# Another beginning and another seam into the last stage of a hybrid attention and pooling encoder block

**Profiler page.** How to read it: one execution, slowest core, us unless ns; L and a number is a source line. 1 busy time by engine, 2 the same in 40 slices (tenths; PEclk the granted TensorE clock), 3 DMA queues, 4 the chain that set the end, 5 groups by cost and what they waited for, 6 DMA issues and landing times.

```text
span 1504.7 us, 23533 instructions; the slowest of 8 cores (1464.7 to 1504.7 us)
## 1 busy us (share of the span) xinstructions
PE 1350.7 (90%) x7724; PEld 670.1 (45%) x7872; DVE 788.5 (52%) x1182; ACT 599.6 (40%) x825; POOL 303.1 (20%) x236
## 2 busy tenths in 40 slices
PE   0869999899999999699999977979999999999995
PEld 0334444444555554355555543434444444444442
DVE  1434554454555554354556565655665665664633
ACT  2225555554543333233233331224444444444444
POOL 0100111111023213000000013333242423242410
PEclk9969999999999999899999997989999999999998
DMA  9825866665687677977465185557586757564621
GB/s 226 202 64 120 191 171 176 172 176 134 140 157 155 125 148 125 144 140 149 83 140 120 36 183 131 108 151 177 149 181 150 172 148 170 158 163 125 173 105 81
DMA packets 196852, 218.98 MB, mean 146 GB/s; under 512 B 85318, under 2 KB 134207, under 8 KB 195584
## 3 DMA queue, kind: packets, MB, share of 16 engines
q1 hardware_dynamic: 155664, 141.99, 36.7%
q0 software_dynamic: 28896, 41.68, 18.7%
q10 hardware_dynamic: 12176, 33.82, 7.1%
HBM read 208.19 MB, written 50.94 MB: 172 GB/s over the span
## 4 chain that ended last, share of the span: by engine, by line
PE 69%; DMA 13%; DVE 6%; SPq 6%; issue 4%; ACT 2%; DVEq 0%; ACTq 0%; POOL 0%; POOLq 0%
PE p_pj L823 11%; PE p_pj L831 8%; PE p_od L958 5%; PE p_st L978 5%; PE p_pj L842 4%; PE p_st L823 4%; PE p_pj L839 4%; PE p_st L938 3%; PE p_st L1000 3%; PE p_pj L978 3%; PE p_st L989 2%; SPq L620 2%; PE p_od L978 2%; DMA d_scr<-s_odb 2%; DMA s_masks<-pd_scr 2%
## 5 line engine op out<-in xcount | busy, mean ns | idle before, releaser
L1130 ACT ACTIVATE s_psb<-p_st 128x1024 bf16<-128x1024 f32 x192 | 182.8, 985 | 287.9 <-PE p_st L938 167.4
L831 PE MATMUL p_pj<-s_xnb,s_ws 128*128 128x320 bf16 (+3 forms) x1003 | 165.7, 315 | 0.2
L823 PE MATMUL p_pj<-s_ws,s_xnb 128*128 128x512 bf16 x664 | 159.2, 382 | 4.4 <-issue 1.8
L1582 POOL TENSOR_TENSOR s_merged<-s_mg 128x512 bf16<-128x512 f32 x64 | 86.6, 1354 | 259.7 <-DVE s_mg L1408 259.7
L1357 DVE TENSOR_TENSOR s_pmb<-s_psb,s_masks 128x1024 bf16<-128x1024 bf16 x128 | 89.5, 699 | 88.4 <-ACT s_psb L1130 64.9
L1365 DVE COPY s_odb<-p_od 128x1024 f32<-128x1024 f32 x96 | 117.1, 1219 | 35.0 <-DMA d_scr<-s_odb 31.6
L958 PE MATMUL p_od<-s_pmb,s_va 128*128 128x256 bf16 (+2 forms) x960 | 104.9, 252 | 26.1 <-DVE s_odb L1365 21.2
L1592 POOL TENSOR_TENSOR s_o<-s_o,s_o 128x512 f32<-128x512 f32 x60 | 98.3, 1638 | 142.9 <-DMA s_o<-o_scr 138.3
L1550 POOL TENSOR_SCALAR s_ws<-s_stg,s_gain 128x512 bf16<-128x512 f32 x48 | 75.4, 1580 | 254.7 <-DMA s_stg<-w_in 254.7
L831 PEld LDWEIGHTS p_pj<-s_xnb,s_ws 128*128 128x128 bf16 x1008 | 92.2, 97 | 70.9 <-issue 0.3
L1263 DVE TENSOR_TENSOR s_kb<-p_pj,s_rb 128x320 bf16<-128x320 f32 (+3 forms) x126 | 65.0, 528 | 75.5 <-PE p_pj L831 74.4
(11 more groups left out here) (195 smaller groups left out, 1999.6 us busy)
## 6 DMA issues: line engine op xcount, KB each, us to landing
o_scr<-s_odb SPq DMA_DIRECT2D x192, 128.0 KB
s_o<-o_scr SPq DMA_DIRECT2D x90, 256.0 KB, 6.4
s_rowb<-x ACTq DMA_DIRECT2D x39, 512.0 KB, 10.5
s_xt<-x_nat SPq DMA_DIRECT2D x32, 512.0 KB, 6.8
s_xnb<-x_res POOLq DMA_DIRECT2D x12, 1280.0 KB, 13.8
s_xres<-x SPq DMA_DIRECT2D x28, 512.0 KB, 5.6
out<-s_xres SPq DMA_DIRECT2D x28, 512.0 KB, 3.1
s_stg<-w_in ACTq DMA_DIRECT2D x12, 1024.0 KB, 12.8
```

Of the source, the lines that this page charges most:

```text
L823: ins = PE.matmul(out, lhsT=xtokens(S, t, dc), rhs=w[:, 2, dc, :] if kind == "v" else wai[:, dc, :], start=(dc == 0), stop=(dc == 7))
L831: ins = PE.matmul(out[:, 0:n], lhsT=w[:, 0, dc, 128 * p:128 * p + 128], rhs=x[:, dc, c0:c0 + n], start=(dc == 0), stop=(dc == 7))
L1130: ACT.activation(out=psb[n % 2][:, :, 0:m], in_=st_of(u, half)[:, :, 0:m], func=AF.Exp, scale=0.125).then_inc(sem("exp"), 1)
```

**Timings so far.**

- median of 3 runs: 1503.22 us (1499.53 to 1508.78)
- the profiled execution's own time: 1506.63 us
- its span, slowest core: 1504.7 us (the cores: 1464.7 to 1504.7)
- TensorE matmul busy: 1350.7 us, 90%
- VectorE, ScalarE, GpSimd busy: 788.5, 599.6, 303.1 us
- moved in the first three fortieths of the span (37.6 us each): at 226, 202 and 64 GB/s

**Reference program.**

```python
h = rmsnorm(x, norm_gain)                       # x (4, 8192, 1024) f32
a_in, a_gate, q, k, v, b_gp, g_logits = split(h @ w_in)   # 512, 512, 1536, 1536, 1536, 512, 2048 columns
# branch A: centred mean of 2/4/8/16 tokens minus the token, per group of 128 channels
y_a = ((pool(a_in) @ w_pool) * pool_scale * silu(a_gate)) @ w_proj_a
# branch B: 3 groups of 8 heads of 64, 129 keys at strides 1, 4, 16 around each query
for g, dil in enumerate((1, 4, 16)):
    s_g = q_g . k_g[pos + dil * (-64..64)] / 8 + bias_g       # relative-position bias
    out_g, den_g = exp(s_g) @ v_g, sum(exp(s_g))
y_b = ((sum_g out_g) / (sum_g den_g) * silu(b_gp)) @ w_proj_b
merged = sigmoid(gA) * y_a + sigmoid(gB) * y_b
out = rmsnorm(x + merged @ w_out, final_gain)
```

**Change tried.** In the beginning the bias table and the one-hot table are loaded first, then one packed tensor of the column constants in place of four small ones, then weights in the order of their use. V of the first block is projected over five banks in two halves of the contraction, each as soon as its half of inputs and weights is there. ScalarE computes the mask rows first and issues their trip through DRAM itself; the squares of the first rows follow. Inputs of the second block and the pooling weights wait for the fifth weight load. In the seam the denominator rows have 16 partitions of 256 elements, are spilled before the sums and are waited for by a semaphore of their own; one gate group more is left until after the last values; the third sums' tiles of block 0 and the output weights change places, so that the output weights are loaded once block 0's sums have been used. In the last stage block 0 takes two first branches ahead, and the inputs of later blocks are asked for and normed earlier.

```diff
+    spread = [("rb", 2)] if S == 1 and p == 0 else []
+    return [("v", S, t) for t in vtiles(S, p)] + spread + [("k", S, p, i) for i in range(len(kparts(S)))]
...
     if now == 0 and p == 0:
-        out += [("wf", kc) for kc in range(8)]
-    if now == 0 and p < 2:
-        out += [("u", 0, t) for t in ((0, 1, 2), (3, 4))[p]]
+        out += [("q", S, p)] + [("wf", kc) for kc in range(8)]
+    if now == 0 and p == 1:
+        out += [("u", 0, t) for t in range(5)]
     if S == NSTEP:
-        out.append(AHEAD[2 * p + 1])
+        out += AHEAD[2 * p + 1:2 * p + 2] if p < 3 else []
     else:
         if group_of(S) == 0:
             out += [("u", S, t) for t in vtiles(S, p)]
-        out.append(("q", S, p))
+        if now or p:
+            out.append(("q", S, p))
...
+def first_branch(c, oc):
+
+    if c == 0 and oc < 2:
+        return (0, 1) if oc == 0 else ()
+    return (oc,) if c < 8 else ()
+
+
+FIRST_V = [("v", 0, t) for t in range(5)]
+
+
 def prologue():
 
-    out = [("v", 0, t) for t in range(5)] + [("rb", 0), ("rb", 1)]
+    out = [("rb", 0), ("rb", 1)]
     out += [("k", 0, p, i) for p in range(4) for i in range(2)] + [("q", 0, p) for p in range(4)]
-    return out + [("fl", 0, p) for p in range(4)] + [("rb", 2)]
+    return out + [("fl", 0, p) for p in range(4)]
...
+    cst = small("cst", [128, 30], F32)
+    gain, bg_f, ps_f, valid = cst[:, 0:8], cst[:, 8:24], cst[:, 24:28], cst[:, 28:30]
...
-    dr = [at(f"dr{i}", o, [8, T], F32) for i, o in enumerate((RB, QB, QB + 2048))]
-    sel = at("sel", PSB, [8, T], F32)
-    obx = [[at(f"ox{p}{g}", o, [128, T], F32) for g, o in enumerate(row)]
-           for p, row in enumerate(((VB + 8704, VB + 10752, VB + 12800), (VB + 14848, QB + 4096, QB + 6144)))]
+    dr = [at(f"dr{i}", VB + 13824 + 1024 * i, [16, 256], F32) for i in range(3)]
+    sel = at("sel", PSB, [16, 2 * T], F32)
+    obx = [[at(f"ox{p}{g}", XB + 6144 * p + 2048 * g, [128, T], F32) for g in range(3)] for p in range(2)]
...
+    LOADW = {(8, 2): "AG", (12, 1): "GA1", (13, 1): "GB0", (14, 1): "BG", (15, 1): "GA0", (16, 1): "GB1",
+             (17, 1): "PAB0", (18, 1): "PAB1"}
...
-                SP.dma_start(out=os_d.ap()[g, p, 64 * j:64 * j + 64, o:o + 512],
-                             in_=odb[k][64 * j:64 * j + 64, j, :]).then_inc(sem(("spl", k)), 16)
...
-                SP.dma_start(out=dst, in_=row).then_inc(sem(("spl", k)), 16)
+                SP.dma_start(out=dst, in_=row).then_inc(sem(("spd", k)), 16)
+            for j in range(2):
+                SP.dma_start(out=os_d.ap()[g, p, 64 * j:64 * j + 64, o:o + 512],
+                             in_=odb[k][64 * j:64 * j + 64, j, :]).then_inc(sem(("spl", k)), 16)
...
-            src = ds_d.ap()[g].rearrange("(h n) -> h n", h=8)
-            SP.dma_start(out=dr[g][:, :], in_=src[:, 0:512]).then_inc(sem("dr" if g < 2 else "dr2"), 16)
+            for k in range(2):
+                sp.wait_ge(("spd", k), 32 * (32, 32, 48)[g])
+            src = bass.AP(ds_d, 32768 * g, [[4096, 8], [256, 2], [1, 256]])
+            SP.dma_start(out=dr[g][:, :], in_=src).then_inc(sem("dr" if g < 2 else "dr2"), 16)
 
         def denominators_in():
 
-            sp.wait_ge(*K.at["rp", 3])
...
-        SP.dma_start(out=gain[:, :], in_=ng_d.ap().rearrange("(dc p) -> p dc", p=128), allow_slow_non_contiguous=True).then_inc(sem("cgain"), 16)
-        SP.dma_start(out=identf[:, :], in_=ident_d.ap()).then_inc(sem("cident"), 16)
-        weights0(0)
-        weights0(1)
         SP.dma_start(out=rb_aug[0:32, :], in_=rb_d.ap()).then_inc(sem("cbias"), 16)
         SP.dma_start(out=onehot[0:33, :], in_=onehot_d.ap()).then_inc(sem("cbias"), 16)
-        SP.dma_start(out=valid[:, :], in_=valid_d.ap()).then_inc(sem("cvalid"), 16)
+        SP.dma_start(out=cst[:, :], in_=cst_d.ap()).then_inc(sem("cgain"), 16)
+        weights0(0)
+        SP.dma_start(out=identf[:, :], in_=ident_d.ap()).then_inc(sem("cident"), 16)
         SP.dma_start(out=anti, in_=anti_d.ap()).then_inc(sem("cident"), 16)
-        for n in range(2, 6):
+        for n in range(1, 6):
             weights0(n)
-        sp.wait_ge("pvx", 3)
-        for g in range(3):
-            mask_out(g)
-        mask_in(0)
         SP.dma_start(out=band[:, :, :], in_=band_d.ap().rearrange("p (a b) -> p a b", b=144)).then_inc(sem("const"), 16)
-        SP.dma_start(out=bg_f[:, :].rearrange("p (j oc) -> p j oc", j=2), in_=bg_d.ap().rearrange("j (oc p) -> p j oc", p=128),
-                     allow_slow_non_contiguous=True).then_inc(sem("const"), 16)
-        SP.dma_start(out=ps_f[:, :], in_=psc_d.ap().rearrange("(g p) -> p g", p=128), allow_slow_non_contiguous=True).then_inc(sem("const"), 16)
-        for b in range(3):
-            rs_out(b)
+        rs_out(0)
+        rs_out(1)
...
-                if S == 23 and p < 2:
-                    attention_in(0, p, (0, 1))
-                if S == 23 and p == 2:
-                    pooled_in(0, 2)
-                    attention_in(0, 0, (2,))
-                if S == 23 and p == 3:
-                    pooled_in(0, 3)
-                    attention_in(0, 1, (2,))
+                if S == 23:
+                    if p >= 2:
+                        pooled_in(0, p)
+                        attention_in(0, p - 2, (2,))
+                    attention_in(0, p, (0,))
...
         spill(4 * NSTEP - 1)
-        attention_in(0, 2, (0,))
-        attention_in(0, 3, (0,))
         attention_in(0, 2, (2,))
-        spilled(95)
         rows_in(2)
         attention_in(0, 3, (2,))
+        r_in(2)
+        x_in(2, 0)
+        x_in(2, 1)
+        denominators_in()
         for g in range(2):
-                if oc == 0 and c + 2 < 8:
-                    r_in(c + 2)
+                if oc in (1, 3) and c + 2 < 8:
+                    x_in(c + 2, (oc + 3) // 2)
...
-                if oc % 2 == 0 and c + 2 < 8:
-                    x_in(c + 2, oc // 2)
+                if oc == 6 and c + 3 < 8:
+                    r_in(c + 3)
+                    x_in(c + 3, 0)
+                    x_in(c + 3, 1)
...
-            pe.wait_ge("sel", 1)
+            pe.wait_ge("sel", 2)
             pe.wait_ge("rec0", 1)
             out = fill(("rp", p))
-            ins = PE.matmul(out, lhsT=sel[0:8, 128 * p:128 * p + 128], rhs=dr[0][0:8, :],
-                            start=True, stop=True)
+            for k in range(2):
+                ins = PE.matmul(out[:, 256 * k:256 * k + 256], lhsT=sel[0:16, 512 * k + 128 * p:512 * k + 128 * p + 128],
+                                rhs=dr[0][0:16, :], start=True, stop=True)
...
+        outs = {}
+        for half in range(2):
+            pe.wait_ge(*((("xh", 0), 16) if half == 0 else x_at[0]))
+            pe.wait_ge(*conv_at[0, half])
+            for key in FIRST_V:
+                if half == 0:
+                    outs[key] = fill(key)
+                for dc in range(4 * half, 4 * half + 4):
+                    ins = PE.matmul(outs[key], lhsT=xtokens(0, key[2], dc), rhs=ws[0][:, 2, dc, :], start=(dc == 0), stop=(dc == 7))
+                if half == 1:
+                    filled(ins, key)
         pe.wait_ge("cident", 32)
         for key in prologue():
             project(key)
+        pe.wait_ge(*K.at[("e",) + FIRST_V[-1]])
...
+        ACT.preload_act_table_set("natural_log_exp_and_others")
+        for g in range(3):
+            act.wait_ge(*K.at["bias", g])
+            ACT.activation(out=pvx[0:24, g, :], in_=bank(("bias", g))[0:24, :], func=AF.Exp).then_inc(sem("pvx"), 1)
+        act.wait_ge("pvx", 3)
+        for g in range(3):
+            ACT.dma_start(out=pd_d.ap()[8 * g:8 * g + 8, :], in_=pvx[8 * g:8 * g + 8, g, :]).then_inc(sem("pdw"), 16)
+        act.wait_ge("pdw", 48)
+        act.wait_ge(("stg0", 1), 16)
         rows(4)
-        ACT.preload_act_table_set("natural_log_exp_and_others")
+        ACT.dma_start(out=masks[:, 0:8, :], in_=bass.AP(pd_d, 0, [[1, 128], [512, 8], [1, 256]])).then_inc(sem(("mask", 0)), 16)
         squares((-1, 0))
         root(0)
         root(1)
-        for g in range(3):
-            act.wait_ge(*K.at["bias", g])
-            ACT.activation(out=pvx[0:24, g, :], in_=bank(("bias", g))[0:24, :], func=AF.Exp).then_inc(sem("pvx"), 1)
-        for key in prologue():
+        for key in FIRST_V:
             evac(key)
+        act.wait_ge(("stg0", 5), 16)
         rows(8)
-        squares((-1, 1))
-        root(2)
         for S in range(NSTEP):
...
-            total = dr[0][:, :].rearrange("h (b m r) -> h b m r", b=2, r=r)
-            DVE.tensor_tensor(out=total, in0=total, in1=dr[g][:, :].rearrange("h (b r m) -> h b m r", b=2, r=r),
+            total = dr[0][:, :].rearrange("h (m r) -> h m r", r=r)
+            DVE.tensor_tensor(out=total, in0=total, in1=dr[g][:, :].rearrange("h (r m) -> h m r", r=r),
                               op=ALU.add).then_inc(sem("drsum"), 1)
...
-        convert(0)
-        convert(1)
-        diagonals(0)
-        convert(2)
-        convert(3)
-        evac(("rb", 0))
```

(126 more changed lines are left out.)

3 lines of the change are left out of this document (removed).

**Forecast.** TensorE was taken as the limit almost everywhere, with gains only where it idles: 1503 - 17 (beginning) - 8 (seam) - 6 (last stage) = 1472, with a little lost to a lower clock 1474 us, range 1459 to 1491.

**Outcome.** Change in run time: +2.3%.

The changed kernel takes 2.3% longer. The ratio of its time to that of the kernel before is 1.0234, with a 95% interval of 1.0187 to 1.028, and it rests on runs of 1528.71 and 1539.81 us.

The account below looks back on a forecast made before the run.

Parts of the forecast that it names:

- The beginning: Start of the kernel: table and masks early, V near 18 us, first scores near 66 us; gain of 17 us.
- The seam: Seam into the last stage: earlier, shorter denominator rows, one projection kept back, sums not behind norming; gain of 8 us.
- The last stage: Last stage: inputs asked for earlier and normed by the fifth step; gain of 6 of the 20.0 us wait.
- a discount: Last stage: the rest of the 20.0 us wait for normed inputs, lost to transfers of sums in the same queue.
- The strongest way to the other side: Output weights loaded late and loads put off at the beginning stall TensorE by as much as the starts gain: 1506 us.
- the sum: Whole kernel: 1503 - 17 - 8 - 6 = 1472 us, from beginning, seam and last stage.

**Why the prediction was wrong.**

**The main cause.** The kernel became slower, by 2.3% in its ratio (1.0234) and by 1.5 to 1.6% in the traced stretches of the mean core, mainly because of the new order of loads in SyncE's queue in the regular blocks of the last stage. A loss of over 1% had been given a chance of 0.02. With two of its moves taken back, the input loads of turns 1 and 3 behind the pooled sums and those of turn 6 in turn 7, and everything else as changed, the ratio is 0.9896 (0.9869 to 0.9922): the kernel is then faster than before, and the stretch from block 1 to block 7 takes 415.8 us, against 450 to 452 us with the changed order and 420.6 us before.

**The beginning, forecast to gain 17 us: lost 13.** The step that failed is that, with the table and the masks early, the first scores would come near 66 us. Table and masks did come early: TensorE's wait for the table fell from 33.9 to 5.3 us and that for the masks vanished, and V started at 22.9 us (18 had been forecast, 39 was before). But the prediction followed only the loads that had been waited for, and not the ones that now stood behind others. The squares of the token rows give the scales for K, Q and V, which TensorE gets as matrices with the scales on the diagonal; before, their loads were the first thing that ScalarE asked for, and the scales were there at 20 us on one core and 26 us on another, before anyone waited for them. Now they were asked for only after the masks' trip and the second weight load, at 26.7 us, and the fifth row landed near 54.6 us, so TensorE waited 23.9 us for the diagonals and the first Exp came at 90.6 us instead of 85.4. With the rows asked for at once it came at 82.4 us, so that even this order wins only 3 us over before and not 17: the fifth row's load was asked for at 24.0 us, took 23 us and landed at 47.0 us. The change had also put VectorE's diagonals behind the conversion of the fourth weight load, which ended at 48.8 us in that run. The other 8 us were lost in the first two steps, where the next rows' squares stood between the first Exp and the second: with them put back ahead of it, the eight pairs took 93.2 us instead of 101.4. The prediction did name loads put off as a risk, but not these.

That ScalarE issues the masks' trip and the row loads itself gave them no way past the weights: two of its row loads took 12.76 and 13.84 us to land while SyncE's weight loads were under way; before the change the first row load of the same core, asked for at 1.06 us, had landed by 4.73 us. The Trainium skill says in "DMA: Bandwidth & Descriptors", Issuing engines are not separate DMA queues, that transfers started by different engines run on the same 16 DMA engines and interleave. The trace agrees with it, by these three times.

**The seam, forecast to gain 8 us: gained 9.** From pair 92 to the first merge the kernel took 58.8 us instead of 67.5; the wait for the reciprocals on core 5 fell from 11.6 to 2.4 us. This step was right in its size, and the waits agree with its mechanism, though no run takes its parts (earlier rows, shorter rows, the projection kept back) one from another. One row was read wrongly for it: of the 21.2 us that TensorE waited for the sums' buffer, counted as the seam's, 13.1 us were a single wait at 617 us, far ahead of the seam.

**The last stage, forecast to gain 6 us: lost 29 to 31.** (It goes through blocks of 512 tokens, each in eight turns of about 8.6 us.) The step that failed is that asking for inputs earlier and norming them earlier would win 6 us of the wait for normed inputs. The wait did shrink: TensorE no longer waits for them from block 2 on (the wait of 9.0 us at the head of block 1 on core 5 was replaced by one of 12.1 us for the attended tile). What the prediction took off as a discount, some of the win "lost to transfers of sums in the same queue", was the whole matter: the loads moved forward made those behind them late, and that cost more than the waits won. Two things happen in SyncE's queue, and each was taken apart by a run:

- The input loads of turns 1 and 3 stood ahead of the pooled sums and had to wait until VectorE had freed their buffer. The sums behind them came late, and VectorE, which needs them in the same turn, waited 29.6 us for them (none before). With the sums issued first, this wait was gone and the stretch took 436.8 us.
- A row of scales and two input loads of 512 KB each stood in turn 6 ahead of the residual row and the last sums, which VectorE needed at once. VectorE's longest wait for a residual row on core 5 was 10.6 us (5.1 before). With these loads one turn later it was 4.5 us and the stretch took 431.9 us. The Trainium skill says in "DMA: Bandwidth & Descriptors", Queues, rings and completion order, that on each DMA engine descriptors of one ring are consumed in order. The 10.6 and 4.5 us agree with that, though they do not tell the order in the queue from a mere share in the same DMA engines.

Either delay comes back through VectorE: it takes its work in a fixed order, so a late pooled sum or residual row delays the multiplications that make the next block's attended tile, and TensorE, which had not waited for that tile before, now waited about 3 us for it at the head of most blocks. Then the clock adds to the bill. In the run that moved only the token rows of the beginning and left the last stage as changed, the 30 us of core 5 (450 against 420) are 17 us more idle and 13 us more busy time for the same matmuls, with 23.3 us at 1.2 GHz (18.2 on the mean core, against 0.9 before). With both moves taken back, the waits for the tile (0.5 us left on core 5) and the time at 1.2 GHz (1.4 us on the mean core) were gone together.

**The strongest way to the other side named the output weights first, and they cost nothing.** It was that the output weights, loaded only when the first sums have been used, and the loads put off at the beginning stall TensorE. The loads put off at the beginning did cost, but as the token rows told above. The output weights stayed late in all runs, and the stretch went back to 421.4 us when only the order of loads and norming was put back.

**What the sum left out.** The prediction looked for TensorE's idle time in the beginning and the seam alone, and the text ahead of it names low slices only there; but the profile's page before has TensorE at 6 tenths from 602 to 640 us too (and the seam's low slices at 865 to 940 us, not 830 to 900). That is in pairs 48 to 64, which got 9 us shorter. On three of the cores before, TensorE had one long wait there, of 18.3, 7.6 and 19.5 us, for the buffer of sums or for the next inputs; on the same three after, 4.9 us was the longest, while on core 6 it rose from 1.0 to 9.8 us. The change also spreads the loads of the last weights over more steps there. That these are the same thing is argued and was not tried.

**What to carry to other kernels.**

In a queue whose entries wait for buffers, an early load is a gate for everything behind it: ahead of each load that is moved forward, list what it now stands in front of, when each of those is needed, and on whose progress the moved load itself waits. That nobody waits for a load in the profile may be only because it goes first; the row loads here became the longest wait of the beginning once they went third. And the gain of a beginning is not the wait that vanishes but the start of the first work that needs everything, so follow each of its inputs to its new landing before adding up.

**What the runs showed of the hardware.**

Short waits can cost TensorE more than their length. A wait of 2.9 us at the head of a block on core 5 after the change was followed by matmuls at the lower of its two clock levels: the first four took 1.87 us, where four after a wait of 2.9 us in the next block took 1.02 us. These are TensorE's timeline rows of the two waits (start, us, line, shape, count, idle before):

```profile
1037.90 1.87 PE L986 MATMUL p_st<-s_BT,s_lwPAB 128*128 128x512 bf16 x4 [2.89 <-DVE s_BT L1354]
...
1114.42 1.02 PE L986 MATMUL p_st<-s_BT,s_lwPAB 128*128 128x512 bf16 x4 [2.92 <-DVE s_BT L1354]
```

The windows around the first of them (stretch, us, busy us of PE, PEld, DVE, ACT, POOL, granted clock, DMA share, GB/s) say the same with a granted clock of 0.71, against 1.00 behind it:

```profile
1038.00:1043.00 5.00, 5.00 (x17) 1.91 (x17) 3.85 (x5) 2.83 (x4) 0.00 (x0) 0.71 0.55 150
1043.00:1100.00 57.00, 57.00 (x265) 25.83 (x264) 32.85 (x46) 24.56 (x35) 19.84 (x13) 1.00 0.56 140
```

So waits of equal length may or may not be followed by the lower clock. Summed over the blocks of the stretch this was an estimated 9 us on the mean core of the run that moved only the token rows of the beginning (half of its 18.2 us at 1.2 GHz), nearly a third of that stretch's loss of 29 to 31 us, which no row of waits shows.
